# Issuing the loads of the listed experts in the order in which TensorE uses them

**Profiler page.** The page is one execution under the profiler, slowest core; times in us unless marked ns, Lnnn a source line. Parts: engine busy times, 40 slices in busy tenths (PEclk is TensorE's granted clock), DMA queues, the critical chain, the costliest instruction groups (busy, mean ns, idle before and its releaser), DMA issues.

```text
span 769.7 us, 10989 instructions
## 1 busy us (share of the span) xinstructions
PE 699.7 (91%) x4246; PEld 512.5 (67%) x4246; DVE 335.4 (44%) x615; ACT 292.1 (38%) x537; POOL 199.5 (26%) x171
## 2 busy tenths in 40 slices
PE   4999999998999999999999996699999999997940
PEld 3688888887887798888777885454445555454520
DVE  4349897989776422465479136600000000000008
ACT  6322656473354643654544033021222222222123
POOL 2044443332151141433453000212122221211110
PEclk9999999999999999999999997699999999999985
DMA  7904333040030030214941248999999999999827
GB/s 232 339 39 164 110 110 109 2 151 15 14 138 14 1 111 2 70 42 165 381 145 57 77 169 342 376 374 394 418 399 418 396 419 397 419 417 419 339 95 280
DMA packets 45330, 164.66 MB, mean 214 GB/s; under 512 B 9500, under 2 KB 13612, under 8 KB 32478
## 3 DMA queue, kind: packets, MB, share of 16 engines
q1 hardware_dynamic: 39966, 155.52, 52.4%
q0 software_dynamic: 5312, 8.42, 3.1%
HBM read 154.09 MB, written 19.53 MB: 226 GB/s over the span
## 4 chain that ended last, share of the span: by engine, by line
PE 83%; DVE 5%; ACT 4%; issue 3%; DMA 2%; POOL 1%; DVEq 0%; SPq 0%; POOLq 0%; ACTq 0%
PE bank L970 14%; PE bank L472 13%; PE bank L474 13%; PE bank L473 13%; PE bank L1004 7%; PE bank L967 5%; PE bank L945 3%; PE bank L998 2%; PE bank L600 2%; PE bank L981 2%; PE bank L863 1%; PE bank L631 1%; PE bank L621 1%; PE bank L803 1%; PE bank L788 1%
## 5 line engine op out<-in xcount | busy, mean ns | idle before, releaser
L1264 POOL TENSOR_TENSOR w_lo<-arena,w_hi 128x1024 fp32r<-128x1024 f32 x36 | 86.1, 2396 | 211.5 <-ACT w_hi L1427 211.5
L472 PE MATMUL bank<-h_hi,w_hi 128*128 128x512 f32 x320 | 128.3, 401 | 0.4 <-DVE arena L1977 0.4
L474 PE MATMUL bank<-h_hi,w_lo 128*128 128x512 f32 x320 | 125.0, 391 | 0.0
L473 PE MATMUL bank<-h_lo,w_hi 128*128 128x512 f32 x320 | 124.6, 389 | 0.0
L970 PE MATMUL bank<-arena 128*64 128x256 f32 x896 | 105.6, 390 | 7.9 <-issue 7.1
L970 PEld LDWEIGHTS bank<-arena 128*64 128x64 f32 x896 | 65.1, 140 | 38.3 <-issue 8.5
L2344 DVE TENSOR_TENSOR arena<-arena,bank 64x256 f32<-64x256 f32 x28 | 11.5, 412 | 180.1 <-ACT arena L1778 180.1
L1889 DVE SCALAR_TENSOR_TENSOR bank<-arena,bank 128x512 f32<-128x512 f32 x116 | 78.7, 749 | 0.1
L1388 POOL DMA_INDIRECT y_rows<-arena,row_half x28 | 28.0, 1000 | 165.0 <-ACT arena L1799 153.5
L474 PEld LDWEIGHTS bank<-h_hi,w_lo 128*128 128x128 f32 x320 | 60.1, 188 | 13.1
L472 PEld LDWEIGHTS bank<-h_hi,w_hi 128*128 128x128 f32 x320 | 60.1, 188 | 12.9 <-DVE arena L1977 0.6
(11 more groups left out here) (361 smaller groups left out, 1136.6 us busy)
## 6 DMA issues: line engine op xcount, KB each, us to landing
arena<-in_w_expert_down_dram SPq DMA_DIRECT2D x33, 1024.0 KB, 20.6
arena<-in_w_expert_gate_dram SPq DMA_DIRECT2D x33, 1024.0 KB, 17.9
arena<-in_w_expert_up_dram SPq DMA_DIRECT2D x33, 1024.0 KB, 21.6
arena<-in_w_in_dram SPq DMA_DIRECT2D x8, 2048.0 KB, 8.1
arena<-in_x_dram SPq DMA_DIRECT2D x8, 512.0 KB, 7.6
arena<-in_w_in_dram SPq DMA_DIRECT2D x4, 1024.0 KB, 10.6
y_rows<-arena SPq DMA_DIRECT2D x8, 512.0 KB, 10.1
arena<-in_w_out_dram SPq DMA_DIRECT2D x2, 2048.0 KB, 11.0
```

The source lines that it names most:

```text
L472: pe.matmul(o, wh, xh, start=first, stop=False)
L473: pe.matmul(o, wh, xl, start=False, stop=False)
L474: return pe.matmul(o, wl, xh, start=False, stop=last)
L1264: gp.tensor_tensor(as_raw(w_lo[pslot(s)], s), raw(s), as_raw(w_hi[pslot(s)], s).bitcast(F32), ALU.subtract)\
```

**Old kernel.**

| What | Value |
|---|---|
| Median of 3 executions | 771.15 us (770.96 to 771.22) |
| Profiled execution, its own time | 771.41 us |
| Span of the profile | 769.7 us |
| TensorE matmul busy | 699.7 us (91%) |
| Queue q1 | 155.52 MB, 52.4% of 16 engines |
| Chain that ended last | PE 83%, DVE 5%, ACT 4%, issue 3%, DMA 2% |
| Loads of gate, of up, of down | 33 each, 1024.0 KB each; 17.9, 21.6 and 20.6 us from issue to landing |
| Idle time of TensorE ahead of L970, whole span | 7.9 us, 7.1 of it put down to "issue" |

**Computes.**

```python
weights = gp * ev                       # top 1 group, top 2 experts in it
expert_id = gi * EXPERTS_PER_GROUP + ei
...
for e in range(N_EXPERTS):              # 32 experts, D_MODEL 1024, D_EXPERT 256
    hid = jax.nn.silu(t @ w_expert_gate[e]) * (t @ w_expert_up[e])
    out = out + combine[:, e:e + 1] * (hid @ w_expert_down[e])
...
return rms_norm(x, final_norm_gain)
```

**Modification.** The loop over the listed experts keeps the load of each down for the next turn. Gate and up of step s are issued as before, after `ex_gu` of the step six before; then the down of step s - 1 is issued, after its own wait. The first turn issues no down, and the last down is issued behind the loop. The queue's order was g6 d6 g7 d7 g8 d8 ... g32 d32 (g is gate and up, d is down, by step), and becomes g6 g7 d6 g8 d7 ... g32 d31 d32. The waits, the slots, the bytes and everything outside the loop are the same.

```diff
@@ -1185,8 +1185,12 @@
                 i = step_of[s] - NSLOT
                 wait(sp, "ex_gu", i + 1)
                 expert_gu(s, e)
-                wait(sp, "ex_d", outs(i))
-                expert_dn(s, e)
+                if i > 0:
+                    wait(sp, "ex_d", outs(i - 1))
+                    expert_dn(*late)
+                late = s, e
+            wait(sp, "ex_d", outs(NSTEP - 1 - NSLOT))
+            expert_dn(*late)
             wait(sp, "ex_gu", step_of[26] + 1)
             sp.dma_start(gain3, a["final_norm_gain"].partition_broadcast(P)).then_inc(S["ld_part2"], 16)
```

**After the run.** The kernel needs nearly the same time, 0.49% less.

The kernel after took 767.17 us, the median of 4 executions (765.73 to 769.38), against 771.18 us for the kernel before (770.96 to 772.37). The ratio is 0.9951, with a 95% interval of 0.9927 to 0.9975: 4.0 us, or 0.5%, faster. Run again later (11 executions) it took 767.84 us against 771.14, ratio 0.9954 (0.9936 to 0.9971). The profiled execution was the longest of the first four, 769.38 us, and its span is 767.7 us.

The account below looks back on a forecast made before the run. The prediction took full DMA engines and a busy TensorE, later waiting for gate and up weights, as the bounds of the listed experts; 771.15 - 2.5 - 0.7 = 767.95, so 768.0 us, range 766.3 to 770.1 us.

Parts of the forecast that it names:

- the tail: End of the expert stage: last gate and up land one down sooner, near 730.9 instead of 733.4, taking 2.5 us off.
- the last wait is for weights: TensorE's idles ahead of gate and up, 7.1 us in all, the last 1.99 us, were read as weight waits.
- the delayed down would not stop TensorE: In the last steps, the down now behind gate and up lands near 733.4, before its matmuls start near 734.5.
- The strongest way to the other side: A down 2 MB further back lands late and stops TensorE for 2.5 us: 773.6 us; chance of slower 0.05.
- the 0.7 us at the start: From 500 to 520 us, issuing gate sooner may win back half of 1.4 us of lost transfer, 0.7 us.
- the DMA engines are full at 420 GB/s from 500 to 700 us: Over the listed experts, DMA share is 1.02 at 420 GB/s, so the weight stream has no room to go faster.

**Why the prediction was right, and where it was not.**

**The sum.** The prediction said 768.0 us, a gain of 3.2 us made of 2.5 at the end of the expert stage and 0.7 at its start. Measured were 767.2 us and a gain of 4.0 us (ratio 0.9951, 0.9927 to 0.9975), in a second session 3.3 us (0.9954, 0.9936 to 0.9971).

**The main cause.** The end of the expert stage is set by a full weight stream, and the change puts the last gate and up one down nearer to the front of it. Exchanging only the last gate and up with the down ahead of it, and leaving all other loads as they were, took 768.8 us against 771.1 (ratio 0.9964, 0.9947 to 0.9982), and the last gate and up began 2.0 us sooner, counted from the first transpose of the stage. Its load landed 2.5 us sooner by the same count, which is the size foretold for the tail; 0.5 us of it was lost because TensorE was not free yet, as it had waited only 1.99 us there before. With the whole change its earlier steps move up too, and it waited 1.97 us for the last gate and up in both profiles.

**That the last wait is for weights** was an argument from the idle time and is now shown in two ways. The landings answer to the starts: before, the last up was issued at 704.37 us, landed 28.9 us later, at 733.3, and the step that needs it began at 733.40; after, it was issued at 699.73, landed 29.9 us later, at 729.6, and the step began at 729.72. It began within 0.2 us of that landing in each of the seven profiles in which TensorE waited there. And with one down of 1.05 MB left out in the middle of the list, TensorE's work being the same, the kernel took 768.6 us against 772.1 (0.9955, 0.9938 to 0.9972).

**That the order is what counts, not the moment of issue,** holds for most of it. With the new order, but each gate and up held back until the down matmul that it waited for before, the kernel took 768.5 us against 771.1 (0.9977, 0.9961 to 0.9994), and the last gate and up began 2.1 us sooner, against 2.8 and 3.8 us in the two profiles of the whole change. The last up landed 28.9 us after its issue in that run too, so a queue stands ahead of it, and its place there counts for more than the moment at which it joins. The Trainium skill, DMA: Bandwidth & Descriptors, section Queues, rings and completion order, says that on each DMA engine the descriptors of a ring are consumed in ring order; the exchange of the last pair, with the last gate and up sooner by 2.0 us, agrees.

**That the delayed down would not stop TensorE** was right too. The down of the step before the last was issued at 702.05 us and landed 30.0 us later, at 732.1; its matmuls, ready only after gate and up, began at 734.88, and at 732.82 in a profile with no slow step, where that load had landed at 731.8. The only wait ahead of down matmuls from 695 to 745 us is 0.5 us for ScalarE, as it was in the kernel before. The strongest way to the other side, a stall on a down and 773.6 us, did not come.

**The term that was mis-sized** is the 0.7 us at the start. Its reason was that from 500 to 520 us the stream lost 1.4 us while the loop waited for a down matmul, that the sooner gate wins back half, and that the full queue carries it to the end. The stream won back about all of it. Counted from the first transpose of the stage, the DMA engines moved 382 to 390 GB/s in the first 40 us in the three profiles that issue gate and up sooner in all steps or in all but the last six, and 369 to 372 in the four with the old moments of issue, one of which has the new order. After 200 us they were still ahead, 406 GB/s against 402 or 403: about 0.6 MB, or 1.5 us. So it is the sooner issue that fills the queue better, and the lead lasts. With the new order kept for all but the last six steps, the last gate and up began 1.3 us sooner, about twice the 0.7 us; the time fell by 0.1% (0.9989, 0.9972 to 1.0006), which does not exclude that nothing reached the end. Nor is it one gap that the sooner issue closes: with the first pair alone exchanged, the first 40 us moved 378 GB/s, the last gate and up began no sooner (0.2 us later), and the time fell by 0.2% (0.9983, 0.9967 to 0.9999). The term was sized from a row that does not carry it: the DMA share of 0.95 from 500 to 520 us was 0.99 in another profile with the same loads up to there and the same 371 GB/s. The total does not tell the two sizes apart: with 1.3 us in place of 0.7 the forecast gain would be 3.8 us instead of 3.2, and both lie within the intervals of both sessions. That the total fits is no proof of this term.

**A reading that was too wide** is that the DMA engines are full at 420 GB/s from 500 to 700 us. Over that whole stretch the trace before has 406 GB/s, and the 420 belong to its last 20 us. One down takes 2.5 to 2.6 us at either rate, so the sum does not change.

**A part that the prediction left out** is the clock at the last step. It took the last gate and up as 3.67 us, but in the first profile after the change it took 5.36 us, at a granted clock of 0.50 at 732 to 733 us, the 1.2 GHz level. That execution ran 769.4 us, the other three of its session 765.7 to 767.3. The kernel before had such a step as well, at 710.15 us, where waits of 1.10 and 1.99 us behind it took up the loss.

**What to carry to other kernels.**

Where one queue is full and its consumer waits at the end, order the loads by first use. What counts is the bytes ahead of the last load that is waited for, here one down of 1.05 MB or 2.0 to 2.5 us, and exchanging only the last gate and up with the down ahead of it brought most of the gain. While loads land 29 us after their issue, look at what stands ahead in the queue first. Issuing sooner pays where the queue still has room, here in the first 40 us of the stage, where it was worth about 1.3 us at the step that waits last, a gain that the times alone do not prove. Measure such a gain from a fixed point of the stage to the step that waited, since two profiles of one kernel differed by 1.0 us even so. And know the next bound: in the second profile after the change the last down was issued at 707.3 us and landed 27.2 us later, at 734.5, only about 1 us before its matmuls at 735.65, so this trick is nearly used up.

**What the runs showed of the hardware that was not expected.**

A slow clock is free in one place and dear in another. Seven of the eight profiles of this work, that of the kernel before among them, have one or two gate-and-up steps between 700 and 735 us of 5.33 or 5.36 us instead of 3.67. Each stands right behind an idle of 1.95 to 2.66 us of TensorE, and seven more idles of that length have no slow step behind them. In the kernel before, the rows around such a step are these (busy by stretch, PEclk third from last):

```profile
709.00:710.00 1.00, 0.00 (x0) 0.00 (x0) 0.00 (x0) 0.00 (x0) 0.72 (x1) 1.00 1.02 426
710.00:711.00 1.00, 0.85 (x8) 0.74 (x10) 0.00 (x0) 0.00 (x0) 0.00 (x0) 1.00 1.07 434
711.00:712.00 1.00, 1.00 (x9) 0.78 (x6) 0.00 (x0) 0.00 (x0) 0.00 (x0) 0.62 0.98 401
712.00:713.00 1.00, 1.00 (x7) 0.65 (x5) 0.00 (x0) 0.00 (x0) 0.00 (x0) 0.50 0.96 401
```

The granted clock fell from 1.00 to 0.50 (2.4 to 1.2 GHz) about 1 us after TensorE had begun to work again at 710.15. A later wait took up this loss of 1.7 us wherever one followed. In the first profile after the change and in the one with the first pair alone exchanged, the slow step was the last gate and up, where nothing later could take it up. The Trainium skill, TensorE: Matmul & The Clock Gate, section Part 1, calls it a gate that passes part of the pulses according to how busy the array has lately been; the rows agree in the two levels, 1.00 and 0.50, while the seven idles without a slow step show that an idle of this length alone does not decide it.

SyncE's own instructions agree with a full queue. Early in the stage, from 498 to 508 us in the trace before, an issue of 1.05 MB took 0.33 to 0.38 us; in the last steps of both kernels it took 1.4 to 5.7 us. That the queue ahead is the reason was not tested by itself. These are lines on the last up load, from the trace before and the trace after (ns of the issue, its start, and us to landing).

```profile
L1141 SPq DMA_DIRECT2D arena<-in_w_expert_up_dram x1: 4432/4432/4432, 704.4 to 704.4; - x1
...
DMA to landing us min/median/max: 28.9/28.9/28.9
```

```profile
L1141 SPq DMA_DIRECT2D arena<-in_w_expert_up_dram x1: 2232/2232/2232, 699.7 to 699.7; - x1
...
DMA to landing us min/median/max: 29.9/29.9/29.9
```
